# Relative-position bias and mask of differential attention: from a matmul before the exponential to a multiplication after it

### What is the reference?

```python
def _diff_attn(q, k, v, q_pos, k_pos, rel_bias, lam):
    s = jnp.einsum('bqhcd,bkhcd->bhcqk', q, k) * (A_HALF_DIM ** -0.5)      # 64 ** -0.5 = 0.125
    bias = rel_bias[_t5_bucket(k_pos[None, :] - q_pos[:, None])]           # one value per head and distance
    s = s + jnp.transpose(bias, (2, 0, 1))[None, :, None]
    allowed = (k_pos[None, :] // CHUNK) <= (q_pos[:, None] // CHUNK)       # CHUNK = 64
    s = jnp.where(allowed[None, None, None], s, -jnp.inf)
    p = jax.nn.softmax(s, axis=-1)
    w = p[:, :, 0] - lam * p[:, :, 1]                                      # two maps, c = 0 and 1
    return jnp.einsum('bhqk,bkhe->bqhe', w, v)
```

### What does the change do?

`BT` and `BTS`, which held eight times the bias with the mask as -80000, are turned into their exponentials once, by ScalarE. The matmul that put them into the scores' bank is gone, and so are its operands' waits. VectorE multiplies the two nearest blocks of `PT` by the table in place, as a new piece `NM` at the head of each tile's heads. `PV` takes the chunks from the second on first, then the first one, far half before near half, and waits for `NM` ahead of the near half.

```diff
@@ work_order
         for h in range(4):
             for q in range(nq):
+                if q == 0:
+                    out.append(("NM", n, h))
                 out.extend(slots[h * nq + q])
                 if h > 0 and q == min(1, nq - 1):
                     out.append(("POST", n, h - 1))
@@ tensor_program, QK
-                    near_j = max(j0, last - 1) if q == 0 and k == 0 else j1
-                    if near_j < j1:
-                        pe.matmul(sc[:, near_j - j0 : j1 - j0, :, :], idb[:, :], bias[:, h, 2 - (j1 - near_j) : 2, 0:w].unsqueeze(2).to_broadcast([128, j1 - near_j, 2, w]), start=True, stop=False)
-                    for j in [*range(near_j, j1), *range(j0, near_j)]:
+                    for j in range(j0, j1):
                         s = key_slot(n, j)
-                        mm = pe.matmul(sc[:, j - j0, :, :], keys[:, h, s * 128 : (s + 1) * 128], qT[:, n % 2, h, :, 0:w], start=j < near_j, stop=j < near_j or j == last)
+                        mm = pe.matmul(sc[:, j - j0, :, :], keys[:, h, s * 128 : (s + 1) * 128], qT[:, n % 2, h, :, 0:w], start=True, stop=True)
                     mm.then_inc(full[b], 1)
@@ tensor_program, PV
                 for c in range(2):
-                    for q in range(len(chunks(n))):
+                    first = True
+                    for q in [*range(1, nq), 0]:
                         p = place[n, x, q] % NPT
-                        for k, (j0, j1) in enumerate(halves(n, q)):
+                        for k, (j0, j1) in reversed(list(enumerate(halves(n, q)))):
                             at.wait_ge(*copied("QK", n, (x, q), k))
+                            if q == 0 and k == 0:
+                                at.wait_ge(near_ready, 4 * n + x + 1)
...
@@ scalar_program
+            elif kind == "SETN":
+                at.wait_ge(bias_ready, 2)
+                act.activation(out=BT[:, :, :, :], in_=BT[:, :, :, :], func=AF.Exp, scale=0.125).then_inc(bias_exp, 1)
...
@@ vector_program
+            elif kind == "NM":
+                w = width_of(n)
+                table = BTS if n == SAMPLE else BT
+                p = place[n, x, 0] % NPT
+                at.wait_ge(bias_exp, 2)
+                at.wait_ge(*copied("QK", n, (x, 0), 0))
+                j0, j1 = halves(n, 0)[0]
+                near_j = max(j0, j1 - 2)
+                pt = PT[:, p, 0, (near_j - j0) * 2 * w : (j1 - j0) * 2 * w].rearrange("p (j c t) -> p j c t", c=2, t=w)
+                dve.tensor_tensor(pt, pt, table[:, x, 2 - (j1 - near_j) : 2, 0:w].unsqueeze(2).to_broadcast([128, j1 - near_j, 2, w]), ALU.mult).then_inc(near_ready, 1)
```

More of the change, by code:

```diff
@@ L593, in build_program @@
     q_zero = sem("q_zero")
-    bias_prep, bias_ready = sem("bias_prep"), sem("bias_ready")
+    bias_prep, bias_ready, bias_exp, near_ready = (sem(n) for n in ("bias_prep", "bias_ready", "bias_exp", "near_ready"))
     scales, lam_prod, lam_exp, lam_ready = (sem(n) for n in ("scales", "lam_prod", "lam_exp", "lam_ready"))
@@ L754, in tensor_program @@
                 w = width_of(n)
-                last = blocks_of(n) - 1
                 keys = KS if n == SAMPLE else KT
-                bias = BTS if n == SAMPLE else BT
                 at.wait_ge(k_bf, n + 1)
                 at.wait_ge(*copied("Q", n, 0))
-                at.wait_ge(bias_ready, 2)
                 if n == SAMPLE:
-                    at.wait_ge(*copied("SETN", 0, 0, 0))
-                    at.wait_ge(*copied("SETN", 0, 0, 1))
                     for j in range(2):
@@ L790, in tensor_program @@
                 at.wait_ge(*free(*piece))
-                nb = blocks_of(n)
+                nq = len(chunks(n))
                 for c in range(2):
-                    for q in range(len(chunks(n))):
+                    first = True
+                    for q in [*range(1, nq), 0]:
                         p = place[n, x, q] % NPT
-                        for k, (j0, j1) in enumerate(halves(n, q)):
+                        for k, (j0, j1) in reversed(list(enumerate(halves(n, q)))):
                             at.wait_ge(*copied("QK", n, (x, q), k))
+                            if q == 0 and k == 0:
+                                at.wait_ge(near_ready, 4 * n + x + 1)
                             for j in range(j0, j1):
                                 o = (2 * (j - j0) + c) * w
-                                mm = pe.matmul(bank[b][0:w, c * 130 : (c + 1) * 130], PT[:, p, k, o : o + w], values[:, key_slot(n, j), x, :], start=q == 0 and k == 0 and j == j0, stop=j0 == 0 and j == j1 - 1)
+                                mm = pe.matmul(bank[b][0:w, c * 130 : (c + 1) * 130], PT[:, p, k, o : o + w], values[:, key_slot(n, j), x, :], start=first, stop=q == 0 and k == 0 and j == j1 - 1)
+                                first = False
                     mm.then_inc(pv_done, 1)
@@ L898, in scalar_program @@
                 act.activation(out=lamt[:, :, :], in_=bank["pS0"][:, 128:384].rearrange("p (k d) -> p k d", k=4), func=AF.Copy).then_inc(out["pS0"], 1)
+            elif kind == "SETN":
+                at.wait_ge(bias_ready, 2)
+                act.activation(out=BT[:, :, :, :], in_=BT[:, :, :, :], func=AF.Exp, scale=0.125).then_inc(bias_exp, 1)
+                for k in range(2):
+                    at.wait_ge(*copied("SETN", 0, 0, k))
+                act.activation(out=BTS[:, :, :, :], in_=BTS[:, :, :, :], func=AF.Exp, scale=0.125).then_inc(bias_exp, 1)
             elif kind == "SETC":
```

### What did one profiled run look like?

The page is one execution under the profiler, slowest core; times in us unless marked ns, Lnnn a source line. Parts: engine busy times, 40 slices in busy tenths (PEclk is TensorE's granted clock), DMA queues, the critical chain, the costliest instruction groups (busy, mean ns, idle before and its releaser), DMA issues.

```text
span 1725.3 us, 39697 instructions; the slowest of 8 cores (1711.1 to 1725.3 us)
## 1 busy us (share of the span) xinstructions
PE 1520.5 (88%) x13518; PEld 897.2 (52%) x13518; DVE 901.1 (52%) x1800; ACT 904.2 (52%) x1856; POOL 583.7 (34%) x812
## 2 busy tenths in 40 slices
PE   4577998989999888999999767999998999999984
PEld 3244755666767455666777454444444444444432
DVE  2256565545545666656564430326365553636466
ACT  2234556566776455676777532435445353545353
POOL 2455454544444555555444440100101110010012
PEclk9799999999999999999999878899999999999997
DMA  9746213242311221121111234744544555454433
GB/s 194 116 73 90 76 58 82 68 99 57 93 38 44 68 75 59 53 75 51 62 55 46 63 89 88 170 132 129 159 139 137 164 155 151 132 169 120 137 101 146
DMA packets 113895, 173.08 MB, mean 100 GB/s; under 512 B 33985, under 2 KB 74961, under 8 KB 113698
## 3 DMA queue, kind: packets, MB, share of 16 engines
q1 hardware_dynamic: 90962, 131.21, 25.4%
q0 software_dynamic: 22736, 39.33, 11.9%
HBM read 132.57 MB, written 60.00 MB: 112 GB/s over the span
## 4 chain that ended last, share of the span: by engine, by line
PE 51%; DVE 14%; DMA 12%; issue 9%; ACT 6%; POOL 4%; SPq 3%; DVEq 1%; another core or an unknown queue 0%; ACTq 0%; POOLq 0%
PE pS L837 5%; PE pA L825 5%; PE pB L825 5%; DMA vo<-T 5%; PE pB L690 4%; PE pO L799 4%; PE pA L690 4%; PE pS L825 4%; PE pM L860 3%; PE pT L860 3%; DMA w<-w_in 3%; PE pS L778 2%; SPq L1462 2%; PE pA L707 2%; PE pB L811 2%
## 5 line engine op out<-in xcount | busy, mean ns | idle before, releaser
L943 ACT ACTIVATE PT<-pS 128x512 bf16<-128x512 f32 (+2 forms) x390 | 213.9, 573 | 87.9 <-PE pS L778 87.3
L690 PE MATMUL pB<-w,xnT 128*128 128x512 bf16 x640 | 156.0, 388 | 10.8 <-DMA w<-w_in 10.5
L799 PE MATMUL pO<-VA,PT 128*128 128x130 bf16 x2176 | 146.2, 222 | 18.1 <-DVE T L1138 15.8
L690 PE MATMUL pA<-w,xnT 128*128 128x512 bf16 x640 | 153.5, 383 | 6.7 <-DMA w<-w_in 6.1
L837 PE MATMUL pS<-U,cw 128*32 128x512 bf16 (+3 forms) x2560 | 128.5, 344 | 23.2 <-DMA U<-u_scr 15.8
L799 PEld LDWEIGHTS pO<-VA,PT 128*128 128x128 bf16 x2176 | 134.2, 99 | 25.4 <-issue 22.7
L778 PE MATMUL pS<-qT,KT 128*128 128x256 bf16 x726 | 132.2, 275 | 11.9 <-ACT PT L943 11.9
L943 ACT ACTIVATE PT<-pM 128x512 bf16<-128x512 f32 (+1 forms) x194 | 111.4, 574 | 57.0 <-PE pM L778 56.7
L1179 DVE SCALAR_TENSOR_TENSOR u<-tb,pB 128x512 bf16<-128x512 f32 (+2 forms) x72 | 45.3, 629 | 131.1 <-PE pB L825 106.4
L825 PE MATMUL pA<-XN,w1a 128*128 128x512 bf16 (+2 forms) x432 | 97.4, 371 | 10.1 <-ACT tb L969 7.1
L837 PEld LDWEIGHTS pS<-U,cw 128*32 128x32 bf16 x2560 | 57.5, 99 | 82.5 <-issue 41.7
(11 more groups left out here) (202 smaller groups left out, 3196.2 us busy)
## 6 DMA issues: line engine op xcount, KB each, us to landing
U<-u_scr SPq DMA_DIRECT2D x224, 135.0 KB, 3.0
x_scr<-xg SPq DMA_DIRECT2D x33, 512.0 KB, 2.6
x1n<-x_scr SPq DMA_DIRECT2D x33, 512.0 KB, 4.6
xg<-x SPq DMA_DIRECT2D x32, 512.0 KB, 4.2
xt<-x_scr POOLq DMA_DIRECT2D x32, 512.0 KB, 6.1
y<-xt SPq DMA_DIRECT2D x32, 512.0 KB, 2.9
ko<-T SPq DMA_DIRECT2D x32, 256.0 KB, 4.4
vo<-T SPq DMA_DIRECT2D x32, 256.0 KB, 4.5
```

Source lines behind the costliest of these rows:

```text
L690: mm = pe.matmul(bank[b][:, :], input_of(piece[1])[:, dt, :], w0[:, j, dt, :], start=dt == 0, stop=dt == 7)
L799: mm = pe.matmul(bank[b][0:w, c * 130 : (c + 1) * 130], PT[:, p, k, o : o + w], values[:, key_slot(n, j), x, :], start=q == 0 and k == 0 a ...
L943: act.activation(out=PT[:, p % NPT, k, 0:e], in_=bank[b][:, 0:e], func=AF.Exp, scale=0.125).then_inc(out[b], 1)
```

### How fast was the old version?

| | |
|---|---|
| time before, median of 3 runs | 1765.64 us (1721.37 to 1844.6) |
| profiled execution, its time | 1726.84 us |
| its span on the slowest core | 1725.3 us (cores: 1711.1 to 1725.3) |
| PE (TensorE matmul) busy | 1520.5 us, 88% |
| DVE (VectorE) busy | 901.1 us, 52% |
| ACT (ScalarE) busy | 904.2 us, 52% |
| POOL (GpSimd) busy | 583.7 us, 34% |

### Did it help?

Slower: a run takes 0.73% more time than it did.

The changed kernel took 1737.83 us (median of 7 runs) beside 1726.64 us of the kernel before (7 runs): ratio 1.0073, 95% interval 1.0051 to 1.0095. It is slower by 0.7%, about 12.6 us of 1726.64.

The account below looks back on a forecast made before the run. The prediction took TensorE to bound the attention stage: from 1726.84 us, 27 us of bias matmuls come off and 13 us are given back through VectorE's multiplications, a gain of 14 us, so 1712 us, range 1690 to 1750.

Parts of the forecast that it names:

- 27 us of bias matmuls off TensorE: Attention stage: 120 removed bias matmuls at 0.22 us and 8 at 0.11 us, 27 us, all on TensorE.
- TensorE bounds the attention stage: Attention stage: TensorE busy 99.56 of 100 us between 800 and 900 us, 86.79 between 600 and 700, VectorE 60 to 67.
- The give-back: VectorE's added multiplications in attention: about half of the 27 us gain is lost again, 13 us, leaving 14 us.
- A multiplication was put between 0.42 and 0.69 us: VectorE, 512 bf16 values: between a cast's 0.42 us and a PSUM add's 0.69 us, 50 to 86 us in all.
- VectorE's time isn't free: In attention TensorE already waits for in-order VectorE: 38.0 us of transposes for xs, 15.8 us of value products for a bank.
- The strongest way to the other side: VectorE waits for the exponential, delaying each head some 0.5 us: 66 us less 27, 1766 us; over 2% slower had chance 0.12.

### Why was the prediction wrong?

The prediction was 1712 us, 0.8% faster: 27 us of bias matmuls off TensorE, half of it given back by VectorE's new multiplications. Measured were 1737.83 us beside 1726.64, ratio 1.0073 (1.0051 to 1.0095), so the sign was wrong. Two steps failed.

**The main cause is that 27 us of TensorE's time were worth only 5.0 us of the kernel's, and that the 77 us of multiplications put on VectorE cost 17.6 us.** The size of the exchange decided it: a microsecond was worth about as little on one engine as on the other (5.0 / 27 = 0.19 us and 17.6 / 77 = 0.23; the 77 us are those of core 0, 75.8 us in 128 multiplications and the rest in four small ones), but for each one taken off TensorE almost three went onto VectorE, a part of them because VectorE's new operations stand still while GpSimd works. The ledger, from ratios to the kernel before times 1726 us, and beside it when the first matmul of layer 1 starts, mean of the 8 cores, in each profiled execution:

| kernel | ratio | against before | layer 1 starts |
|---|---|---|---|
| before | 1 | | 1007.6 us |
| bias matmuls gone, no multiplication | 0.9971 | -5.0 us | 1002.5 us |
| the same, with a one-operand sum of 0.43 us on VectorE in place of each multiplication | 1.0007 | +1.2 us | 1006.2 us |
| the same, with a two-operand operation of the multiplication's size, nobody waiting | 1.0064 | +11.0 us | 1019.1 us |
| the whole change | 1.0073 | +12.6 us | 1019.5 us |

So: -5.0 us for the matmuls, +6.2 for VectorE's time as such, +9.8 for the collisions, +1.6 (not distinguishable from nothing) for the waits. The starts of layer 1 give -5.1, +3.7, +12.9 and +0.4. The split between the +6.2 and the +9.8 is the least sure: without one run of 1739.69 us of the kernel with the sums it would be +4.8 and +12.0.

1. *"TensorE bounds the attention stage", so its 27 us were entered in full, and half was kept.* This step failed most. The size was right: TensorE's busy time fell by 26.5 us. But without them, and with nothing paid on VectorE, the kernel gained 5.0 us, and with every bias matmul made twice it lost only 6.4. That TensorE was busy 86.79 to 99.56 us of 100 did not make it the bound: up to 995 us its idle time on core 0 grew by 21.5 us when the matmuls were gone. TensorE's waits for `xs` and `om`, which VectorE and GpSimd make and TensorE transposes, and for the value product's bank, which VectorE empties, were 70.7 us before, 82.7 without the matmuls and 61.5 with them doubled, so they make 12.0 us of it. The new order of the value product, farthest keys first, does not hide the gain; without bias matmuls and in the old order the ratio was 0.9987 (0.9941 to 1.0032).
2. *The give-back: half of the gain, 13 us.* It was 17.6 us (1.0073 less 0.9971). A multiplication was put between 0.42 and 0.69 us. The mean of 592 ns lies between them, but by luck: undisturbed it takes 0.41 to 0.43 us, and the longest took 1.536. The stretching came from a mechanism the prediction didn't have: the multiplication reads both operands from SBUF, and when GpSimd is in an operation on 512 columns it ends only after that. On core 0, 52 of the 132 multiplications were issued so; the 48 of 512 columns among them ended 0.26 to 0.29 us after GpSimd's operation. With an equally long operation of one operand in its place, which GpSimd never stretched, the kernel was 9.8 us faster. The Trainium skill, page "SBUF — State Buffer", section "Who interferes with whom", states this rule: a VectorE instruction with two SBUF inputs and a GpSimd instruction that reads SBUF exclude each other, and whichever comes second waits. The traces agree: issued 0.20 us into a GpSimd operation of 1.27 us, the multiplication took 1.36 us and ended 0.29 us after it. They don't show it for every operation of GpSimd: 28 multiplications of 512 columns were issued 0.07 to 0.09 us into one of 1.01 to 1.04 us on 4 columns, and none of them was stretched (0.42 to 0.43 us).
3. *VectorE's time isn't free, since it works in order and TensorE waits for it.* Right. Its plain time cost less than was forecast: the 0.43 us sums, 56.4 us on an engine with a third of its time free, cost 6.2 us (4.8 without the run of 1739.69 us), where 13 were set down for 50 to 86. That is still about as much as all the removed matmuls brought.
4. *The strongest way to the other side: VectorE waiting at the head of the tile's chain for the exponential, 66 us.* VectorE did wait, 62.8 us. But the same work without any wait was as slow (1.0064 against 1.0073). That VectorE had little that others needed while it waited is the likely reason, and is not shown by itself. The kernel with each multiplication last in VectorE's work for its head, where VectorE never waited for the exponential, took 2080.05 us, with TensorE waiting 332.6 us for the product.

What stays open: the one-operand sum also writes only two results where the other writes 512 columns, so the 9.8 us are those of reading a second operand and writing a full result together; the timelines show only that the one operation is stretched by GpSimd and the other is not. How much of the cost another placement between the two tried ones would save was not tried.

### What carries over to other kernels?

Before time is taken off the busiest engine, find out what a microsecond on it is worth: doubling the operation in question is one run and needs no rewrite (27 us more cost 6.4 us here). Do the same for the engine that gets the work: 77 us of new operations on VectorE cost 17.6 us here, though it was busy little more than half of the time. Price an operation that moves to VectorE by what GpSimd does at that moment too, and not by its undisturbed duration alone. Where engines work in order, the place of a hand-over can matter more than its price: with VectorE waiting early, 62.8 us of standing still cost 1.6 us, not distinguishable from nothing; with the same multiplications at the end of each head's work the kernel took 342 us more than with them at the start, a part of it through a lower clock.

### What did the runs show of the hardware?

- A VectorE operation on two SBUF operands of 512 columns that was issued 0.20 and 0.33 us into a GpSimd operation of 1.27 us took 1.36 and 1.21 us instead of 0.41, and ended 0.29 and 0.27 us after it. With nobody waiting for it, 36 of 132 on core 0 were issued during GpSimd's work on 512 columns and all ended 0.27 to 0.29 us after it. A reduction with one operand took 0.43 us in the same places, and never more than 0.436.
- What is left after GpSimd goes by the columns: in the changed kernel stretched multiplications of 512 columns ended 0.26 to 0.29 us after it, three of 256 columns 0.13 to 0.16 and one of 64 columns 0.05, in each case some 0.13 us less than their undisturbed 0.41, 0.28 and 0.18.
- The multiplication takes a median of 187 ns on 64 columns and 426 ns on 512, 0.53 ns a column, where an addition of 512 columns with a float32 operand in PSUM took 0.69 us in the kernel before. The Trainium skill, page "VectorE: DVE Perf Modes", section "What auto-detection actually checks", says that 16-bit operands with step one give a two-input operation its doubled mode; the durations agree with it.
- One operand alone doesn't keep a VectorE operation clear of GpSimd. Scaling `xs` (128x1024, one float32 tensor in SBUF) takes 0.74 us alone. Before, 30 of its 33 executions on core 0 were issued during a GpSimd operation on 512 columns, and ended 0.54 to 0.56 us after it; in the changed kernel, where VectorE comes to it at other moments, 14 did. Its mean fell from 1382 ns to 1149. An undisturbed one of the changed kernel:

```profile
636.64 0.74 DVE L1026 TENSOR_SCALAR xs<-xg,stt 128x1024 bf16<-128x1024 f32 x1
```
